# Gate products of one inference layer: seven block products for eight, weight sums on GpSimd

## The diff under test

Each gate slot of 256 columns is taken as a 2 x 2 block product: the weights in four blocks (two halves of the contraction, two halves of the columns), the tokens in four blocks (two halves of the contraction, two halves of the 384 tokens). Seven products of 8 matmuls with 192 tokens take the place of eight. The sums of token blocks are made once by GpSimd (`token_mix`), the sums of weight blocks by GpSimd for each slot (`weight_mix`, four of 128 x 1024, one gate ahead); ScalarE copies partial sums out of the running bank between products, VectorE adds the parts. The weight sums and the token sums lie in ring slots 4 and 5 during the stage, the modulation rows in slot 3 as two buffers of 1 MB that GpSimd loads (`load_ada`), so gates and branches have three slots. The first three output-weight loads have these slots, and the next wait until slots 3 to 5 are done with. Some semaphores elsewhere are joined under common names; these lines are left out here.

```diff
-GATE_ADA = (4, 4, 4, 4, 4, 4, 0, 0)
+GATE_ADA = ((2, 2, 3), (2, 2, 3), (2, 0, 3), (2, 2, 3), (2, 2, 2), (1, 2, 3), (2, 2, 3), (2, 1, 0))
+HALF = NT // 2
...
-    rest = [("ada", m, k) for m in (2, 3, 4, 5) for k in range(8)]
+    rest = [("ada", 2, k) for k in range(8)]
...
-        out += [rest.pop(0) for _ in range(GATE_ADA[b])]
...
+    place_of = [n % RING if n < N_GATE else (n - N_GATE) % 3 if n < N_OUT else (n - N_OUT) % RING
+                for n in range(N_ALL)]
+    turn_of = [place_of[:n].count(place_of[n]) for n in range(N_ALL)]
...
-        sig = view(Y, 2, 2, NT)
-        gsum = view(Y + 4 * NT, 2, NT)
+        sig_a = [view(Y + 4 * NT * i, 2, NT) for i in range(2)]
+        sig_b = view(Y + 2 * NT, 2, NT)
+        p5_copy = view(Y + 3840, HALF)
+        ada_buf = ring[:, 3, :].rearrange("p (a n) -> p a n", a=2)
+        spare_slots = ring[:, 4:6, :].rearrange("p a b -> p (a b)")
+        def cut(off, width):
+            return spare_slots[:, off:off + 8 * width].rearrange("p (k n) -> p k n", k=8)
+        tok_3, tok_2, tok_4 = cut(0, HALF), cut(1536, HALF), cut(3072, HALF)
+        mix_2, mix_3, mix_4 = cut(4608, P), cut(5632, P), cut(6656, P)
+        h_11, h_12 = hT[:, 0:8, 0:HALF], hT[:, 0:8, HALF:NT]
+        h_21, h_22 = hT[:, 8:KD, 0:HALF], hT[:, 8:KD, HALF:NT]
+        tok_1 = h_12
...
+            w = slot(n, KD, 256)
+            return w[:, 0:8, 0:P], w[:, 8:KD, 0:P], w[:, 0:8, P:256], w[:, 8:KD, P:256]
...
-                sp.wait_ge(used[n % RING], n // RING)
-                sp.dma_start(slot(n, 8, 512), w_out_v[:, k0:k0 + 8, c0:c0 + 512]).then_inc(full[n % RING], 16)
+                sp.wait_ge(used[place_of[n]], turn_of[n])
+                if j == 3:
+                    sp.wait_ge(S["ada_used"], 48)
+                if j in (4, 5):
+                    through(sp, stream.index(("gb", 0, 7)))
...
+            def token_mix(out, a, b, op, n):
+                pool.tensor_tensor(out, a, b, op).then_inc(S["tok_done"], 1)
+                pool.wait_ge(S["tok_done"], n)
+            def load_ada(i):
+                if i < 2:
+                    through(pool, stream.index(("x0", 0, 3)))
+                else:
+                    pool.wait_ge(S["ada_used"], i - 1)
+                m, k = 3 + i // 16, i % 16
+                pool.dma_start(ada_buf[:, i % 2, :], w_ada_v[:, k, m * D:(m + 1) * D]).then_inc(ada_full[i % 2], 16)
+            for n in range(N_GATE):
+                if place_of[n] in (4, 5) and n + RING >= N_GATE:
+                    through(pool, n)
+            pool.wait_ge(S["mod_lat"], KD)
+            pool.wait_ge(S["mod_ctx"], KD)
+            token_mix(tok_3, h_22, h_12, ALU.subtract, 1)
+            token_mix(tok_2, tok_3, h_11, ALU.add, 2)
+            token_mix(tok_4, h_21, tok_2, ALU.subtract, 3)
+            def weight_mix(v, i):
+                n = gate_slot(v)
+                a_11, a_12, a_21, a_22 = quarters(n)
+                if i == 0:
+                    pool.wait_ge(full[place_of[n]], filled[n])
+                elif v:
+                    pool.wait_ge(S["prod_ps"], 6 * (v - 1) + (3, 5, 6)[i - 1])
+                out, a, b, op = ((a_21, a_21, a_22, ALU.add), (mix_2, a_21, a_11, ALU.subtract),
+                                 (mix_3, a_22, mix_2, ALU.subtract), (mix_4, a_12, mix_2, ALU.subtract))[i]
+                pool.tensor_tensor(out, a, b, op).then_inc(S["mix_done"], 1)
+                pool.wait_ge(S["mix_done"], 4 * v + i + 1)
+            for i in range(4):
+                weight_mix(0, i)
+            through(pool, stream.index(("x0", 0, 3)))
+            token_mix(tok_1, h_12, h_11, ALU.subtract, 4)
+            load_ada(0)
+            load_ada(1)
...
-            pool.wait_ge(S["ada_rows"], 4)
-            load_bada(4)
+            loaded = [2]
+            def load_halves(count):
+                for _ in range(min(count, 48 - loaded[0])):
+                    load_ada(loaded[0])
+                    loaded[0] += 1
+            def mix_and_load(b, g):
+                v, count = 2 * b + g, GATE_ADA[b][g]
+                if v == 15:
+                    return load_halves(count)
+                weight_mix(v + 1, 0)
+                load_halves(min(count, 1))
+                weight_mix(v + 1, 1)
+                weight_mix(v + 1, 2)
+                load_halves(count - min(count, 1))
+                weight_mix(v + 1, 3)
+            for b in range(5):
+                mix_and_load(b, 0)
+                mix_and_load(b, 1)
+                if b == 2:
+                    pool.wait_ge(S["ada_rows"], 4)
+                    load_bada(4)
+                load_halves(GATE_ADA[b][2])
+            weight_mix(11, 0)
+            weight_mix(11, 1)
...
+            def product(out, w, x, start):
+                for k in range(8):
+                    mm = pe.matmul(out, w[:, k, :], x[:, k, :], start=(start and k == 0), stop=(k == 7),
+                                   skip_group_check=not start)
+                return mm
+            def gate(v, sums_after):
+                n = gate_slot(v)
+                r1, rw, rz = ps[v % 2][:, 0:HALF], ps[2][:, 0:HALF], ps[3][:, 0:HALF]
+                a_11, a_12, mix_1, a_22 = quarters(n)
+                arrive(n)
+                if v >= 2:
+                    pe.wait_ge(S["c21_done"], v - 1)
+                product(r1, a_11, h_11, True).then_inc(S["prod_ps"], 1)
+                if v:
+                    pe.wait_ge(S["join_done"], 3 * v - 2)
+                product(rw, a_12, h_21, True).then_inc(S["prod_ps"], 1)
+                pe.wait_ge(S["tok_done"], 3)
+                pe.wait_ge(S["mix_done"], 4 * v + 2)
+                pe.wait_ge(S["part_cp"], 4 * v + 1)
+                product(r1, mix_2, tok_2, False).then_inc(S["prod_ps"], 1)
+                if sums_after:
+                    pe.wait_ge(S["c21_done"], v)
+                    ada_sum(sums_after, (v + 1) % 2)
+                pe.wait_ge(S["tok_done"], 4)
+                if v:
+                    pe.wait_ge(S["join_done"], 3 * v - 0)
+                product(rz, mix_1, tok_1, True).then_inc(S["prod_ps"], 1)
+                pe.wait_ge(S["mix_done"], 4 * v + 3)
+                pe.wait_ge(S["part_cp"], 4 * v + 2)
+                product(r1, mix_3, tok_3, False).then_inc(S["prod_ps"], 1)
+                pe.wait_ge(S["mix_done"], 4 * v + 4)
+                pe.wait_ge(S["part_cp"], 4 * v + 3)
+                product(rz, mix_4, h_22, False).then_inc(S["prod_ps"], 1)
+                pe.wait_ge(S["part_cp"], 4 * v + 4)
+                release(product(r1, a_22, tok_4, False), n)
             def gates():
                 pe.wait_ge(S["y_done"], 8)
                 for b in range(8):
-                    if b in (2, 4, 6):
-                        ada_sum(2 + b // 2, 2)
-                    for g, kind in enumerate(("ga", "gb")):
-                        n = stream.index((kind, 0, b))
-                        arrive(n)
-                        w = slot(n, KD, 256)
-                        for j in range(2):
-                            i = 4 * b + 2 * g + j
-                            if i >= 2:
-                                pe.wait_ge(S["sig_done"], i - 1)
-                            for k in range(KD):
-                                mm = pe.matmul(ps[j][:, 0:NT], w[:, k, j * P:(j + 1) * P],
-                                               hT[:, k, :], start=(k == 0), stop=(k == KD - 1))
-                            if j == 0:
-                                mm.then_inc(S["gate_ps"], 1)
-                        release(mm, n)
+                    if b == 3:
+                        pe.wait_ge(S["ada_rows"], 4)
+                    gate(2 * b, 4 if b == 5 else 0)
+                    if b == 5:
+                        pe.wait_ge(S["ada_rows"], 5)
+                    gate(2 * b + 1, 0)
+                    if b in (2, 7):
+                        pe.wait_ge(S["c21_done"], 2 * b + 1)
+                        ada_sum(3 if b == 2 else 5, 0)
...
+            def gate_copies(v):
+                sums, r1, rz = gate_sums(v), ps[v % 2][:, 0:HALF], ps[3][:, 0:HALF]
+                free = v // 2 if v % 2 else v // 2 - 1
+                if free > 0:
+                    act.wait_ge(S["mrg_done"], 2 * free)
+                act.wait_ge(S["prod_ps"], 6 * v + 1)
+                act.activation(sums[:, 0, 0:HALF], r1, ACT.Copy).then_inc(S["part_cp"], 1)
+                act.wait_ge(S["prod_ps"], 6 * v + 3)
+                act.activation(sums[:, 0, HALF:NT], r1, ACT.Copy).then_inc(S["part_cp"], 1)
+                act.wait_ge(S["prod_ps"], 6 * v + 4)
+                if v:
+                    act.wait_ge(S["join_done"], 3 * v - 1)
+                act.activation(p5_copy, rz, ACT.Copy).then_inc(S["part_cp"], 1)
+                act.wait_ge(S["prod_ps"], 6 * v + 5)
+                act.activation(sums[:, 1, HALF:NT], r1, ACT.Copy).then_inc(S["part_cp"], 1)
+                through(act, gate_slot(v))
```

(134 more changed lines are left out.)

118 lines of the change are left out of this document (62 added, 56 removed).

## The computation

```python
def adaln_mod(cond, w_ada, b_ada):
    mod = (jax.nn.silu(cond) @ w_ada + b_ada)[..., None, :]
    return jnp.split(mod, N_MOD, axis=-1)        # N_MOD = 6 rows of 2048

def token_mixer(h, p, ctx_kv_c, ctx_k_rope):
    proj = h @ p['w_in']
    q_c, kv_c, k_r, hy_in, g_a, g_b = jnp.split(proj, IN_SPLITS, axis=-1)
    ...
    merged = jax.nn.sigmoid(g_a) * (attn @ p['w_o_mla']) + jax.nn.sigmoid(g_b) * (hy @ p['w_o_hy'])
    return merged @ p['w_out'], c_kv, k_rope

def trunk_layer(x, mods, p, ctx_kv_c, ctx_k_rope):
    shift1, scale1, gate1, shift2, scale2, gate2 = mods
    mix, c_kv, k_rope = token_mixer(x * (1 + scale1) + shift1, p, ctx_kv_c, ctx_k_rope)
    x = layer_norm(ALPHA * x + gate1 * mix, p['ln1_g'], p['ln1_b'])
    ffn = expert_choice_ffn(x * (1 + scale2) + shift2, p)     # 16 experts, 2048 x 1024
    x = layer_norm(ALPHA * x + gate2 * ffn, p['ln2_g'], p['ln2_b'])
    return x, c_kv, k_rope
```

## Baseline

| | |
|---|---|
| time, median of 3 runs | 2258.91 us (2254.43 to 2259.28) |
| span of the profiled execution | 2253.8 us |
| TensorE matmul (PE) busy | 2133.0 us, 95% |
| weight load (PEld) busy | 1032.7 us, 46% |
| VectorE (DVE) busy | 787.0 us, 35% |
| ScalarE (ACT) busy | 141.2 us, 6% |
| GpSimd (POOL) busy | 64.9 us, 3% |
| DMA | 673.95 MB, 299 GB/s over the span |

### Its profile

The page is one execution under the profiler, slowest core; times in us unless marked ns, Lnnn a source line. Parts: engine busy times, 40 slices in busy tenths (PEclk is TensorE's granted clock), DMA queues, the critical chain, the costliest instruction groups (busy, mean ns, idle before and its releaser), DMA issues.

```text
span 2253.8 us, 18543 instructions
## 1 busy us (share of the span) xinstructions
PE 2133.0 (95%) x8126; PEld 1032.7 (46%) x8126; DVE 787.0 (35%) x1074; ACT 141.2 (6%) x294; POOL 64.9 (3%) x104
## 2 busy tenths in 40 slices
PE   6999999999999999999999899999999999989887
PEld 3455455556555555555444543333333333322222
DVE  4220466557736576700124422221221222221114
ACT  2112300000000000000010100000000000000000
POOL 1010010010000010000100000000000000000001
PEclk8999999999999999999999899999999999999999
DMA  9982046642267565663898499999999999999993
GB/s 350 395 325 105 8 165 224 200 127 94 85 251 260 205 219 206 228 227 112 339 352 334 165 386 436 428 432 431 430 432 431 431 431 431 427 430 432 430 429 137
DMA packets 146347, 673.95 MB, mean 299 GB/s; under 512 B 6881, under 2 KB 83387, under 8 KB 122137
## 3 DMA queue, kind: packets, MB, share of 16 engines
q1 hardware_dynamic: 140386, 653.16, 72.9%
q0 software_dynamic: 5392, 19.53, 2.3%
q10 hardware_dynamic: 488, 0.08, 0.0%
HBM read 666.22 MB, written 6.52 MB: 298 GB/s over the span
## 4 chain that ended last, share of the span: by engine, by line
PE 77%; DMA 17%; DVE 4%; SPq 1%; issue 0%; ACT 0%; DVEq 0%; ACTq 0%
PE ps L809 15%; DMA ring<-in_w_up_dram 13%; PE ps L1017 12%; PE ps L1051 8%; PE ps L1217 7%; PE ps L824 7%; PE ps L839 7%; DMA ring<-in_w_gate_dram 4%; PE ps L739 3%; PE ps L611 2%; PE ps L576 1%; PE ps L942 1%; PE ps L623 1%; PE ps L959 1%; PE ps L943 1%; DMA ring<-in_w_ada_dram 1%
## 5 line engine op out<-in xcount | busy, mean ns | idle before, releaser
L1017 PE MATMUL ps<-ring,arena 128*64 128x512 f32 (+1 forms) x2048 | 467.8, 602 | 43.5 <-DMA ring<-in_w_gate_dram 30.2
L809 PE MATMUL ps<-arena,ring 128*128 128x384 f32 x1024 | 331.9, 486 | 0.0
L1017 PEld LDWEIGHTS ps<-ring,arena 128*64 128x64 f32 (+1 forms) x2048 | 145.0, 137 | 353.8 <-issue 285.8
L1472 DVE SCALAR_TENSOR_TENSOR arena<-ring,arena 128x2048 f32<-128x2048 f32 x120 | 282.2, 2352 | 54.0 <-DMA ring<-in_w_ada_dram 48.9
L809 PEld LDWEIGHTS ps<-arena,ring 128*128 128x128 f32 x1024 | 194.3, 190 | 137.5 <-issue 2.6
L1962 DVE TENSOR_TENSOR arena<-ps,arena 128x512 f32<-128x512 f32 x180 | 115.9, 686 | 397.0 <-PE ps L959 397.0
L1051 PE MATMUL ps<-ring,arena 128*64 128x512 f32 x1024 | 226.3, 598 | 6.7 <-DMA ring<-in_w_down_dram 5.7
L839 PE MATMUL ps<-ring,arena 128*128 128x512 f32 x384 | 169.9, 602 | 3.1 <-DVE arena L1777 3.1
L824 PE MATMUL ps<-arena,ring 128*128 128x384 f32 x512 | 166.4, 486 | 0.0
L1217 PE MATMUL ps<-arena,ring 128*128 128x384 f32 x512 | 165.6, 486 | 0.0
L1051 PEld LDWEIGHTS ps<-ring,arena 128*64 128x64 f32 x1024 | 72.4, 137 | 148.4 <-issue 136.8
(11 more groups left out here) (316 smaller groups left out, 1353.2 us busy)
## 6 DMA issues: line engine op xcount, KB each, us to landing
ring<-in_w_gate_dram SPq DMA_DIRECT2D x30, 4096.0 KB, 20.4
ring<-in_w_up_dram SPq DMA_DIRECT2D x30, 4096.0 KB, 21.7
ring<-in_w_down_dram SPq DMA_DIRECT2D x28, 4096.0 KB, 20.7
ring<-in_w_ada_dram SPq DMA_DIRECT2D x32, 2048.0 KB, 13.8
ring<-in_w_in_dram SPq DMA_DIRECT2D x29, 2048.0 KB, 8.4
ring<-in_w_out_dram SPq DMA_DIRECT2D x24, 2048.0 KB, 11.6
ring<-in_w_ada_dram SPq DMA_DIRECT2D x32, 1024.0 KB, 18.0
ring<-in_w_down_dram SPq DMA_DIRECT2D x8, 2048.0 KB, 15.7
```

The costliest lines, as they stand in the source:

```text
L809: mm = pe.matmul(ps[j][:, 0:NT], w[:, k, j * P:(j + 1) * P], hT[:, k, :], start=(k == 0), stop=(k == KD - 1))
L1017: mm = pe.matmul(ps[j // 4][64 * half:64 * half + m, :], xe_w[g % 2][:, c0:c0 + m], w[:, k4, half * 512:(half + 1) * 512], start=(k == 0), ...
L1472: ins = dve.scalar_tensor_tensor(sums[:, c, :], w[:, j, :], col, sums[:, c, :], ALU.mult, ALU.add)
```

## Measured

Change in run time: -0.9%.

The changed kernel took 2235.96 us (median of 4 runs, 2232.26 to 2241.12), the kernel before beside it 2256.81 us: a ratio of 0.991, 95% interval 0.9893 to 0.9927, or 21 us less. The profiled execution's own time is its span, 2233.6 us, where before it was 2253.8.

What follows compares the result with a forecast made beforehand. The prediction took TensorE's gate and branch products to set the pace from 575 to 1080 us. It summed 2258.9 - 36 (narrower passes) + 6 (output-weight and modulation waits) = 2229 us, range 2213 to 2256.

Steps and rivals of the forecast that it cites:

- The gain by columns: Gate stage: 1792 passes of 192 columns replace 1024 of 384, 7/8 of the columns; at 165 ns each, 36 us less.
- The rival that a weight load holds a narrow pass: Gate stage: passes held at 190 ns take 340 us, kernel ends at 2273 us; slower by over 0.2% had chance 0.14.
- The row that the forecast took as a hint of this rival: Profile row of 256-column passes: 254 ns each, not the 216 their columns ask for, perhaps held by weight loads.
- The weight sums in the stage: Gate stage: four GpSimd sums per gate, 2.7 us each, 11 of a gate's 18.5 us, made one gate ahead.
- the half that the forecast named: Gate stage: about half of VectorE's time is free, with its 2.35 us sums kept and 48 short additions added.
- the 6 us for all that is given back: Fewer output weights in advance where DMA engines are full, and waits for modulation loads: 6 us together.
- The sum -36 + 6 = -30 us: Whole kernel: 36 us less from narrower passes, 6 us more for waits, from 2258.9 to 2229 us.
- the last point of the forecast: Experts' stage: its loads have room before them (DMA share 0.10 from 1260 to 1280 us), so gate gains reach the end.

## Review

### Why the prediction was right in direction and range, and too high in gain

**The main cause, shown.** The kernel is faster because TensorE, which sets the pace of the gate stage, makes 1792 passes of 192 columns in place of 1024 of 384: 36.40 us for two gate slots where it took 41.28, 39 us over the stage. When an eighth product was put back into each gate and all else left, the kernel took 2279.25 us against 2235.96, 43 us more and 23 us over the kernel before. The forecast had 36 us here, from 165 ns a pass; it was 162.5. The gain by columns was right.

**The rival that a weight load holds a narrow pass** at 190 ns did not come: passes follow each other by 162.5 ns, though a weight load is listed with 190 ns, so the loads run under the passes (nanoseconds: least, median, most):

```profile
L914 PEld LDWEIGHTS ps<-ring x768: 190/190/190, 586.2 to 1021.6; 128*128 128x128 f32 x192
```

The row that the forecast took as a hint of this rival, 254 ns for a pass of 256 columns, does not show it: it is the busy time of bursts of six passes, with the tail of each burst's last pass in it. In the chain of the kernel before six of them take 1.30 us, 217 ns for one, which is what their columns ask for:

```profile
245.69 1.30 PE ps L710 x6
```

The Trainium skill, "TensorE: Matmul & The Clock Gate", section "LDWEIGHTS (loading the stationary operand)", gives columns over 1.2 as the ns of a load, by which 128 columns make about 107 ns, an estimate. The trace lists 190 ns for such a load, which is more, and agrees in so far as passes 162.5 ns apart were not held.

**The weight sums in the stage** were rightly taken as hidden: TensorE sat idle before the gate passes for 0.5 us in all, though the GpSimd sums took 3.0 us and not 2.7, and VectorE's modulation sums 2.98 us and not 2.35. VectorE had less time to spare than the half that the forecast named: it was busy for 361 of 467 us. The modulation rows held TensorE up once, for 0.3 us.

**The step that failed is the 6 us for all that is given back.** It was mis-sized: in the two profiled executions 10.3 us went in the output product, 5.1 just before the stage, where the forecast had nothing, and 3.4 in small pieces elsewhere (1.0 in the stage, 1.0 before, 1.4 after), 18.8 in all. The sum -36 + 6 = -30 us had a gain too low by 3 and losses too low by 13 us; the profiled executions differ by 20.2, the medians by 21.

The output product: the forecast named the place, and the full DMA engines, and put it together with other waits at 6 us. It did not follow SyncE's order. SyncE, which issues its loads in order, stood at the third load for 22.3 us, because the last branch product still held its slot, so that only two slots of weights had been asked for ahead of time, where it was five before (of the 24 loads, 19 were issued after 1075 us in the kernel before, and 22 after 1035 us in the changed one). TensorE idled 8.9 us for weights. The other 1.4 us lie beside a granted clock of 0.83 and 0.91 from 1060 to 1100 us, where the kernel before had 0.85 and 1.00 from 1080 to 1120 us; no run shows them apart. With the ring places renamed, so that this load did not have to wait, the kernel took 2225.73 us, 10 us less. That this came through to the end also shows the last point of the forecast right, that the experts' loads have room before them.

Before the stage: the forecast priced GpSimd's sums by GpSimd's time alone. VectorE has its own path there, and its operations that read two operands from SBUF stood still while a GpSimd sum ran: four additions of 0.62 us became 2.7, 2.8, 2.8 and 1.7 us, and from the first product of the Hyena branch's x0 projection to the first gate product 116.7 us passed where 111.7 had. With the token sums moved to 465 us and the first weight sums to 516 us, where VectorE has time to spare, this stretch was 111.7 us again and the kernel took 2228.26 us; with both moved to 548 us, where VectorE's products are waited for, they held TensorE up for 13.4 us and the kernel took 2248.34 us. The Trainium skill, "SBUF — State Buffer", section "Who interferes with whom", says that a VectorE instruction with two SBUF inputs contends with a GpSimd instruction that reads SBUF, that what they contend for is an exclusive lock, and that with one SBUF input at most (outside its two-port modes) there is no contention. The trace agrees: from 0.62 up to 2.83 us, ending 0.4 us behind the GpSimd sum, with two SBUF inputs; 0.35 and 0.47 us unchanged with PSUM as the one input and scalars as the other.

With the ring places renamed and the token sums made earlier, so with both losses mended, the kernel took 2218.57 us, 38 us under the kernel before. That is the gain of the narrower passes nearly whole, and it closes the sum.

### What to carry to other kernels

A sum moved to an idle engine is priced twice: by that engine's time, and by what the neighbour that reads the same memory was doing at that moment; look at the neighbour's timeline there, and choose a place where it has slack. When slots of a ring are lent out, follow the issuing queue in its order: one load that must wait for the last reader holds back all loads behind it, and weights that are in place before a stage with full DMA engines save TensorE's wait in it (8.9 us here, with the engines as full as before). When a matrix product bounds the stage, count its columns: an eighth fewer gave 39 of 330 us, nearly an eighth, even with passes half as wide.

### What the runs showed of the hardware that was not expected

The hold-up between VectorE and GpSimd runs both ways. In the gate stage of the changed kernel GpSimd's sums of 128x1024, which take 2349 ns at the least, take up to 4295 ns, and VectorE's sums of 128x2048 go from 2352 to 2982 ns in the mean, without any larger work in either. The GpSimd sums (nanoseconds: least, median, most), and VectorE's joins in that stage, one kind with both inputs in SBUF and one with an input in PSUM:

```profile
L577 POOL TENSOR_TENSOR ring<-ring x64: 2349/2444/4295, 521.0 to 1003.6; 128x1024 f32<-128x1024 f32 x64
...
L1976 DVE TENSOR_TENSOR arena<-arena 128x192 f32<-128x192 f32 x16 | 26.8, 1672 | 18.3 <-ACT arena L1543 17.7 <-DVE arena L1663 0.2
...
L1962 DVE TENSOR_TENSOR arena<-ps,arena 128x192 f32<-128x192 f32 x16 | 5.7, 357 | 4.1 <-PE ps L914 3.4 <-DVE arena L1663 0.2
```

The same addition of 128x192 took 1672 ns in the mean from SBUF alone and 357 with one input from PSUM. With GpSimd's token and first weight sums moved to 548 us, VectorE operations of 0.56 us next to back-to-back GpSimd sums came out one to each sum, 10.41 us for four. The 57 us that the hold-up cost VectorE over 90 sums of 128x2048 did not show in the time, because VectorE was busy for 361 of 467 us there and TensorE was the one waited for.
